# Projected queries and keys stored a second time, with each head's rows doubled, for the prompt attention's loads

### Which function is being tuned?

```python
z = einsum('btd,dc->btc', rms_norm(x), w_in)           # one projection
q_n, k_c, v_c, k_s, v_s, k_w, v_w, g, q_f, k_f, v_f, f = split(z)
# per head, prompt tokens, for each block of 128 queries:
ls = einsum('bqgrd,bqgmd->bgrqm', qg, ks_sel) * scale + bias_s     # NSA, selected blocks
lw = einsum('bqgrd,bkgd->bgrqk', qg, kw) * scale + bias_w          # NSA, window of 512
lf = einsum('bqhd,bkhd->bhqk', q_f, kf) * scale + decay            # FoX
o  = softmax(l) @ v
# then output projection, norms, and a SwiGLU FFN of width 2816
```

### What was edited?

A second HBM tensor `z2` takes the prompt tokens of each tile as (head of the tile, copy, 64 rows, tokens). After the store of a tile to `zT`, which stays, two further stores write the rows of its two heads to `z2`, each with every row sent twice (the source is broadcast). The semaphore of a slot now counts 48 for a tile in place of 16. The loads of the prompt attention take `z2` in place of `zT`: one of all 128 partitions in place of four (queries of NSA) or of two (shared keys), and two in place of eight (queries and keys of FoX). The loads of the sampled part still read `zT`.

```diff
--- before.py
+++ after.py
@@ -116,6 +116,7 @@
 
 
         zT = nc.dram_tensor("zT", (NZ, P, N), F32).ap()
+        z2 = nc.dram_tensor("z2", (NZ, 2, 2, DH, T), F32).ap()
         vw_nat = nc.dram_tensor("vw_nat", (T, P), F32).ap()
         negck = nc.dram_tensor("negck", (H, T), F32).ap()
         gfT = nc.dram_tensor("gfT", (GF, N), F32).ap()
@@ -231,7 +232,7 @@
     ident, ones, gains, gf_nat, bank = (env[k] for k in ("ident", "ones", "gains", "gf_nat", "bank"))
     eps, pages, w1, chunks = (env[k] for k in ("eps", "pages", "w1", "chunks"))
     pages_loaded, w1_loaded, chunk_loaded = (env[k] for k in ("pages_loaded", "w1_loaded", "chunk_loaded"))
-    zT, vw_nat, negck, gfT = (env[k] for k in ("zT", "vw_nat", "negck", "gfT"))
+    zT, z2, vw_nat, negck, gfT = (env[k] for k in ("zT", "z2", "vw_nat", "negck", "gfT"))
     lf_loaded, w2_loaded, cleared, setup_loaded, new_loaded = (env[k] for k in ("lf_loaded", "w2_loaded", "cleared", "setup_loaded", "new_loaded"))
     lf_rows, q_nsa, q_fox, k_new, lf_new, gates_s, bias_s = (env["ahead"][k] for k in ("lf_rows", "q_nsa", "q_fox", "k_new", "lf_new", "gates", "bias_s"))
     w2k, w2v, pe_rows, rel, rel_rows, onehot, bias_vec = (env["ahead"][k] for k in ("w2k", "w2v", "pe_rows", "rel", "rel_rows", "onehot", "bias_vec"))
@@ -308,7 +309,7 @@
             sp.dma_start(xs_nat[:, :], a["x_sample"].rearrange("s t d -> (s t) d")).then_inc(x_loaded[QT // 2], 16)
             sp.dma_start(pages[:, :], a["page_table"].rearrange("s (p o) -> o (s p)", o=1)).then_inc(pages_loaded, 16)
             for s in range(2):
-                sp.sem_inc(zt_stored[s], 16)
+                sp.sem_inc(zt_stored[s], 48)
                 sp.sem_inc(nat_stored[s], 16)
 
             sp.wait_ge(head_act, GF_ACT + 4)
@@ -321,6 +322,9 @@
                         n = i * 2 + (l["n0"] + s)
                         sp.wait_ge(z_copied, n + 3)
                         sp.dma_start(zT[bass.ds(n, 1)].rearrange("o p n -> p (o n)"), z_stage[:, s, :]).then_inc(zt_stored[s], 16)
+                        for h in range(2):
+                            sp.dma_start(z2[bass.ds(n, 1), h].rearrange("o c d t -> d (o c) t"),
+                                         z_stage[h * DH:(h + 1) * DH, s, 0:T].unsqueeze(1).to_broadcast([DH, 2, T])).then_inc(zt_stored[s], 16)
                     if not l["turn"]:
                         return
                     for s in range(2):
@@ -352,7 +356,7 @@
                 if l is not PLAN[-1]:
                     load_lf(*LF_SEAM[l["name"]])
             for s in range(2):
-                sp.wait_ge(zt_stored[s], 16 + 16 * (NZ // 2))
+                sp.wait_ge(zt_stored[s], 48 + 48 * (NZ // 2))
                 sp.wait_ge(nat_stored[s], NAT_STORED[s])
             sp.wait_ge(gf_stored, 64)
 
@@ -410,7 +414,7 @@
                     for br in range(3):
                         for r in range(RN):
                             pool.dma_start(gates_s[:, r, br:br + 1], gates_dram[br, r * SEQ4:(r + 1) * SEQ4, :].rearrange("s (x o) -> (s x) o", o=1)).then_inc(setup_loaded, 16)
-                    stored = 16 + 16 * (PLAN[-1]["n0"] // 2)
+                    stored = 48 + 48 * (PLAN[-1]["n0"] // 2)
                     for s in range(2):
                         pool.wait_ge(zt_stored[s], stored)
                     pool.wait_ge(cleared, 5)
@@ -677,7 +681,7 @@
                     for s in range(2):
                         n = i * 2 + (l["n0"] + s)
                         dve.wait_ge(z_done, n + 3)
-                        dve.wait_ge(zt_stored[s], i * 16 + 16 * (l["n0"] // 2 + 1))
+                        dve.wait_ge(zt_stored[s], i * 48 + 48 * (l["n0"] // 2 + 1))
                         for b in range(3):
                             tok = slice(b * NB, (b + 1) * NB)
                             last = nc.vector.scalar_tensor_tensor(out=z_stage[:, s, tok], in0=bank[3 * s + b][:, 0:NB], scalar=scale, in1=rstd[:, tok],
@@ -1720,34 +1724,22 @@
 
 def load_queries(eng, env, hp, done):
 
-    rows = env["zT"].rearrange("n p t -> (n p) t")
-    for e in range(2):
-        src = rows[(2 * hp + e) * DH + TILE["q_n"] * P:(2 * hp + e + 1) * DH + TILE["q_n"] * P, 0:T]
-        for half in range(2):
-            eng.dma_start(env["q_nsa"][half * DH:(half + 1) * DH, (hp + 1) % 2, e, :], src).then_inc(done, 16)
+    eng.dma_start(env["q_nsa"][:, (hp + 1) % 2], env["z2"][TILE["q_n"] + hp].rearrange("e c d t -> (c d) e t")).then_inc(done, 16)
 
 
 def load_shared(sp, env, nsa_kv_prompt):
 
-    rows = env["zT"].rearrange("n p t -> (n p) t")
     done = env["kv_loaded"]
-    for half in range(2):
-        part = slice(half * DH, (half + 1) * DH)
-        sp.dma_start(env["k_slc"][part, :, :], rows[(TILE["nsa_kv"] + 2) * P:(TILE["nsa_kv"] + 3) * P, 0:T].rearrange("(g d) t -> d g t", g=G)).then_inc(done, 16)
-        sp.dma_start(env["k_win"][part, :, :], rows[TILE["win_kv"] * P:(TILE["win_kv"] + 1) * P, 0:T].rearrange("(g d) t -> d g t", g=G)).then_inc(done, 16)
+    sp.dma_start(env["k_slc"][:, :, :], env["z2"][TILE["nsa_kv"] + 2].rearrange("g c d t -> (c d) g t")).then_inc(done, 16)
+    sp.dma_start(env["k_win"][:, :, :], env["z2"][TILE["win_kv"]].rearrange("g c d t -> (c d) g t")).then_inc(done, 16)
     sp.dma_start(env["v_slc"].rearrange("p t g d -> p t (g d)"), nsa_kv_prompt[0, 0, :, 3].rearrange("(t p) g d -> p t (g d)", p=P)).then_inc(done, 16)
     sp.dma_start(env["v_win"].rearrange("p t g d -> p t (g d)"), env["vw_nat"].rearrange("(t p) x -> p t x", p=P)).then_inc(done, 16)
 
 
 def load_fox_keys(eng, env, hp, done):
 
-    rows = env["zT"].rearrange("n p t -> (n p) t")
-    for e in range(2):
-        h = 2 * hp + e
-        for half in range(2):
-            part = slice(half * DH, (half + 1) * DH)
-            eng.dma_start(env["low"]["q_fox"][part, hp % 2, e, :], rows[h * DH + TILE["q_f"] * P:(h + 1) * DH + TILE["q_f"] * P, 0:T]).then_inc(done, 16)
-            eng.dma_start(env["low"]["k_fox"][part, hp % 2, e, :], rows[h * DH + TILE["fox_kv"] * P:(h + 1) * DH + TILE["fox_kv"] * P, 0:T]).then_inc(done, 16)
+    eng.dma_start(env["low"]["q_fox"][:, hp % 2], env["z2"][TILE["q_f"] + hp].rearrange("e c d t -> (c d) e t")).then_inc(done, 16)
+    eng.dma_start(env["low"]["k_fox"][:, hp % 2], env["z2"][TILE["fox_kv"] + hp].rearrange("e c d t -> (c d) e t")).then_inc(done, 16)
 
 
 def load_fox_rest(sp, env, fox_kv_prompt, hp):
@@ -1761,7 +1753,7 @@
 
 def fox_loads(hp):
 
-    return 176 * (hp // 2 + 1)
+    return 80 * (hp // 2 + 1)
 
 
 def load_tables(sp, env, c):
@@ -1902,9 +1894,9 @@
                     if kind == "cmp":
                         if e == 0:
                             if hp == 0:
-                                pe.wait_ge(kv_loaded, 224)
+                                pe.wait_ge(kv_loaded, 144)
                             else:
-                                pe.wait_ge(q_loaded[hp % 2], 64 * ((hp + 1) // 2))
+                                pe.wait_ge(q_loaded[hp % 2], 16 * ((hp + 1) // 2))
                         for j in range(4):
                             for par in range(2):
                                 i = QT - 1 - 2 * j - par
```

### What did one profiled run look like?

How to read it: one execution, slowest core, us unless ns; L and a number is a source line. 1 busy time by engine, 2 the same in 40 slices (tenths; PEclk the granted TensorE clock), 3 DMA queues, 4 the chain that set the end, 5 groups by cost and what they waited for, 6 DMA issues and landing times. The chain is left out here.

```text
span 1900.4 us, 35731 instructions
## 1 busy us (share of the span) xinstructions
PE 1760.8 (93%) x13749; PEld 1559.7 (82%) x13749; DVE 1039.2 (55%) x1987; ACT 690.7 (36%) x1363; POOL 254.0 (13%) x565
## 2 busy tenths in 40 slices
PE   7889999799895999989898999989999999899998
PEld 6889999676572766767676879989999999899998
DVE  4423332124353677677766557665666664555665
ACT  4201000222231655666465552133333333244343
POOL 3000005320501223232221000000000000000000
PEclk9989999899996999999898999999999999999998
DMA  4434947644999204040201224112222235311112
GB/s 137 166 93 121 232 147 132 193 155 153 297 341 240 60 4 99 2 101 1 90 2 39 95 81 136 66 61 89 68 90 68 68 101 200 138 45 45 45 39 103
DMA packets 143984, 206.34 MB, mean 109 GB/s; under 512 B 23689, under 2 KB 101944, under 8 KB 143762
## 3 DMA queue, kind: packets, MB, share of 16 engines
q1 hardware_dynamic: 113938, 143.37, 24.4%
q0 software_dynamic: 16480, 52.41, 9.1%
q10 hardware_dynamic: 13408, 8.42, 2.1%
HBM read 163.11 MB, written 45.20 MB: 110 GB/s over the span
## 5 line engine op out<-in xcount | busy, mean ns | idle before, releaser
L183 PE MATMUL psum<-h_parts,down_hi 128*128 128x352 f32 x528 | 172.8, 327 | 16.0 <-DVE h_parts L3124 10.3
L183 PE MATMUL psum<-x_hi,w_hi 128*128 128x352 f32 x528 | 172.9, 327 | 9.4 <-DVE w_lo L631 5.0
L2014 ACT ACTIVATE probs<-psum,neg_max 128x640 f32<-128x640 f32 (+7 forms) x192 | 138.2, 720 | 117.9 <-DVE neg_max L2151 115.6
L184 PE MATMUL psum<-x_lo,w_hi 128*128 128x352 f32 x528 | 172.2, 326 | 0.0
L185 PE MATMUL psum<-x_hi,w_lo 128*128 128x352 f32 x528 | 172.0, 326 | 0.0
L184 PE MATMUL psum<-h_parts,down_hi 128*128 128x352 f32 x528 | 171.4, 325 | 0.0
L185 PE MATMUL psum<-h_parts,down_lo 128*128 128x352 f32 x528 | 171.3, 324 | 0.0
L185 PE MATMUL psum<-hf_hi,op_lo 128*128 128x264 f32 x576 | 163.5, 284 | 0.0
L183 PE MATMUL psum<-hf_hi,op_hi 128*128 128x264 f32 x576 | 163.4, 284 | 0.0
L184 PE MATMUL psum<-hf_lo,op_hi 128*128 128x264 f32 x576 | 163.3, 284 | 0.0
L1936 PE MATMUL psum<-ident,probs 128*128 128x128 f32 x848 | 140.7, 291 | 0.7 <-ACT probsT L2024 0.6
(11 more groups left out here) (432 smaller groups left out, 4173.1 us busy)
## 6 DMA issues: line engine op xcount, KB each, us to landing
fox_ring<-in_cache_fox_kv SPq DMA_DIRECT2D x128, 256.0 KB, 5.7
zT<-z_stage SPq DMA_DIRECT2D x22, 528.0 KB, 2.9
w_ring<-in_w_in POOLq DMA_DIRECT2D x22, 512.0 KB, 5.1
down_ring<-in_w_ffn_down SPq DMA_DIRECT2D x44, 256.0 KB, 2.7
raw<-in_w_ffn_gate SPq DMA_DIRECT2D x9, 1024.0 KB, 7.8
raw<-in_w_ffn_up SPq DMA_DIRECT2D x9, 1024.0 KB, 5.3
h_dram<-stage POOLq DMA_DIRECT2D x8, 1056.0 KB, 6.0
nsa_page<-in_cache_nsa_kv POOLq DMA_DIRECT2D x64, 128.0 KB, 6.2
```

Source lines behind the costliest of these rows:

```text
L183: nc.tensor.matmul(dst, w_hi, x_hi, start=start, stop=False, skip_group_check=onto)
L184: nc.tensor.matmul(dst, w_hi, x_lo, start=False, stop=False, skip_group_check=onto)
L2014: nc.scalar.activation(probs[:, u % 4, 0:n], slot_of(u), ACT.Exp, bias=neg_max[:, u % 4:u % 4 + 1], scale=1.0, accum_out=denom[:, m % 2, a ...
```

### How fast was the old version?

| | before |
|---|---|
| median of 3 runs | 1907.16 us (1904.85 to 1907.87) |
| profiled execution | 1902.13 us |
| its span | 1900.4 us |
| PE busy | 1760.8 us (93%) |
| DVE busy | 1039.2 us (55%) |
| ACT busy | 690.7 us (36%) |
| POOL busy | 254.0 us (13%) |
| bytes moved by DMA | 206.34 MB, mean 109 GB/s |
| hardware queue of the sync engine's loads and stores (q1) | 143.37 MB, 24.4% of 16 engines |

### What was expected?

The prediction took three places to matter: the seam, the projection and its end. It summed -5 + 3 + 4 + 3 = +5 us on 1907.2 us to 1912 us, range 1898 to 1927 us.

### Did it help?

The kernel now needs 1.7% more time.

| | before | after |
|---|---|---|
| median | 1906.38 us (4 runs, 1904.85 to 1907.87) | 1939.53 us (4 runs, 1935.39 to 1941.88) |
| ratio | | 1.0172, 95% interval 1.0152 to 1.0192 |
| span of the profiled execution | 1900.4 us | 1938.3 us |

What follows compares the result with a forecast made beforehand.

Steps and rivals of the forecast that it cites:

- The seam: Between sampled tokens and prompt attention, PE idle 13.20 us: two load issues in place of eight take 5 us off.
- The first stretch: Projection at 200 to 240 us, DMA share 0.96: three tiles add 3 MB, 13 us of that rate; 3 us put on.
- loads that nobody awaits: Projection, 200 to 240 us: part of the 13 us for 3 MB more could slip behind such loads.
- The second stretch: Projection, where an eviction already waited for a store: three stores in the same jam lengthen that wait; 4 us put on.
- a known jam: Projection: a store once took 26.1 us and the eviction stood 11.8 us; that wait was to grow.
- The end of the projection: Last tile's doubled rows queue ahead of the transposed rows, next part waits for both: 1 MB at some 300 GB/s, 3 us.
- The prompt attention: Loads of the later head pairs come long before they are needed, so nothing was put on or off there.
- The way to the other side: Stores fit the slack, jam doesn't grow, seam loses 8 us and some lowered-clock time: 1898 us; faster given 0.33.
- 20 us of slack: Projection: a stage slot returns after two tiles of about 13 us, a store lands in 2.9 us, leaving this as a rule.

Runs made afterwards that it cites:

- the short doubled stores: Kernel before plus the doubled stores, old loads kept, each added store sending only the first 128 tokens of its rows: 1906.18 us, ratio 1.0009.

### Why was the prediction wrong, though its direction was right?

The forecast was 1912 us, 5 us slower, as a sum of 5 us off at the seam before the prompt attention, 3 and 4 us on in two stretches of the projection, and 3 us on at its end. Measured were 1939.5 us, 33 us slower (ratio 1.0172, interval 1.0152 to 1.0192).

- **The main cause.** The doubled stores add 23 MB to a projection in which the DMA engines already had a share of 0.96 in one stretch of 40 us. With these stores alone the kernel takes 1938.0 us, 1.0178 of before; with an eighth of their bytes and all of their issues it takes 1906.2 us, 1.0009. So it is the bytes. About half of the loss is their form: each store reads from 64 partitions only. The same bytes from all 128 partitions take 1921.4 us, 1.0101 (1.0073 to 1.0129), and 1 MB then holds the DMA engines for 2.6 us in place of 4.5 us (share 0.53 against 0.70 in a window of 11 us, 0.29 without).
- **The seam, forecast 5 us off by two long issues in place of eight: 3.1 us off.** Right in kind, about right in size. The new loads alone make the kernel 0.9978 of before (0.9967 to 0.999), 4 us. PE's idle time there fell from 13.20 to 9.55 us. The sync queue had been the last at that barrier; now it is done 7 us before PE starts, and something else, which isn't shown, ends the wait.
- **The first stretch (200 to 240 us), forecast 3 us on: 10.5 us.** This term was mis-sized by a wrong step, that part of the added bytes would slip behind loads that nobody awaits. Nobody awaits the data of those loads, but their issues stand in in-order queues, and an engine's next work stands behind the issues. In the changed kernel a tile's store went out 24.5 us after its eviction (10.3 us before), behind natural-order stores, one of them held up for 7.22 us, and 16 small loads of the sampled tokens' forget logs, and the eviction two tiles later waited 21.63 us. When these 16 loads were made one, that stall went, and the same 11 us were lost on ACT, whose 32 issues of loads of cached keys and values then took 56.45 us in place of 43.54 us; the kernel took 1940.8 us. So the loss goes with the backlog, and the queues decide where it shows.
- **The second stretch (from 300 us on), forecast 4 us on: 20.8 us.** The largest miss. It was forecast that three stores in a known jam would lengthen DVE's wait of 11.8 us for a store. Two things were wrong. That wait cost the kernel before only 1 us, since DVE had 10.9 us of waiting for PE there in any case. And the path is another: DVE waits for PE, PE for ACT, and ACT 19.98 us for a natural-order store. Without the doubled stores of the last four tiles this wait keeps its length (20.15 us). The stores of the tiles before had pushed that 512 KB store from 3.4 us ahead of the store of a bias table (POOL's queue, 1.5 MB, 37 us to land) to 0.6 us behind it. With the table issued 196 us earlier this stall was gone whole, though the table then held up the sync queue elsewhere and the kernel still took 1926.0 us. In four profiles with the store 0.5 to 0.6 us behind the table ACT waits some 20 us. With the same doubled bytes sent from all partitions the store was 2.7 us ahead of the table, and ACT waited 6.75 us. No run changed the order alone, so it is supported, but not isolated, that the order makes most of this stall.
- **The end of the projection, forecast 3 us on (1 MB at some 300 GB/s): 4.9 us.** Right in kind. From the last eviction to PE's first matmul of the next part it is 8.9 us before, 13.8 us in the changed kernel, 8.9 us again without the doubled stores of the last four tiles, and 11.5 us with the same bytes from all partitions. The rate was taken too high for stores from 64 partitions: 1 MB holds the engines for 4.5 us.
- **The prompt attention, forecast at nothing: 5.3 us in one profile.** By the same measure (from its first matmul to the first load of the output weights) it lost 1.2 us with the loads alone, 2.3 us with the stores alone, and 3.6 us with the short doubled stores, which leave its code as before; so a few us of it are spread from run to run. In the changed kernel the granted clock was 0.66 from 20 to 30 us behind the seam, where the kernel before had 1.00 again. With the same loads the part took 322.0 and 321.4 us in two profiles with the clock at 0.66 there, and 319.0 us in two with 1.00 (the changed kernel without the last four tiles' doubled stores, and with the forget logs in one load). Why the clock came back later in two of the four stays open.
- **The way to the other side, 1898 us,** would have needed the stores to fit into 20 us of slack. A slot had that slack in time as a rule, but near 200 us 18 us of small issues already stood ahead of a store in the kernel before, and in the changed kernel the held-up stores came on top.

In the two profiled executions the parts add up to some 38 us, as their spans do; the medians differ by 33 us, so each part may be a few us off.

The Trainium skill bears on the form of the stores. Its page "SBUF — State Buffer", section "Door 1: The DMA port swizzle", states that partitions 0 to 63 reach 8 of the 16 ports of SBUF and gives 196 GB/s for a transfer of 1 MiB from them and 328 GB/s from all 128. This case agrees in direction and in size: 4.5 us against 2.6 us for the same bytes is a factor of 1.7, as is 328 by 196. The ports themselves no run here shows. The same page's section "Can I just issue two DMAs to hit both halves?" states that two concurrent transfers, one for each half, were only 6% better than a single one. The changed kernel sends such pairs, and joining them wins about half of the loss.

### What carries over to other kernels?

A copy made at the store to ease a later load is paid where the store is: read the DMA share of that stretch, and whether the store covers all partitions, before the load's. In-order queues turn spare transfers into awaited ones, so list what stands ahead of each awaited issue, and look for slow large transfers that are issued within a few us of an awaited smaller one: here a shift of 4 us between the two went with a wait of 20 us. The cost of a stall is read from the cadence of the work, not from the idle time in front of it.

### What was not expected of the hardware?

- Stores from 64 partitions hold the DMA engines 1.7 times as long per byte as stores from 128 (4.5 us against 2.6 us for 1 MB).
- The bias table, 1.5 MB from 8 partitions, takes 36.9 us to land in the kernel before, 37.5 us in the changed one, and 35.3 us when it is issued at 104 us. ACT, which waited for a 512 KB store issued 0.6 us behind the table on another engine's queue, went on at 340.67 us, 3 us after the table had landed.
- While the table was on its way at 104 to 139 us, 16 small issues of the sync queue took 41.04 us in place of 18.12 us, at a mean DMA share of only 0.55. Which engines the table fills isn't shown.
- Single issues of the sync and ACT queues also stretch when the DMA as a whole is behind: a natural-order store of 16 KB took 7.22 us to issue in the changed kernel near 200 us (0.70 us before). In the changed kernel with the forget logs in one load, the 32 chunk loads of ACT took 56.45 us in place of the 43.54 us before, at a share of 1.10 in 200:240. The queue itself is held up, and with it the engine.
